# Who splits the weight blocks of a two-layer-block kernel: GpSimd in turn with ScalarE and VectorE, or nearly all on ScalarE and VectorE

### What is the reference?

```python
x = first_block(x, ...)                      # attention, pooling, stick-breaking attention, w_out
for i in range(2):                           # second block
    mix = mlstm_mixer(x, ...) if i == 0 else swa_sink_attention(x, positions, k_sh, v_sh, ...)
    x = layer_norm(DEEPNORM_ALPHA * x + mix, mix_ln_g[i], mix_ln_b[i])
    x = layer_norm(DEEPNORM_ALPHA * x + squared_relu_mlp(x, mlp_w_up[i], mlp_w_down[i]), mlp_ln_g[i], mlp_ln_b[i])
    x = x + jax.nn.sigmoid(x @ ple_w_gate[i] + ple_b_gate[i]) * (p[i] @ ple_w_proj[i])
```

### Which lines change?

GpSimd splits only the blocks at places 0 and 2; all other 84 blocks (43 before) are split by ScalarE and VectorE in block order. The points of the program at which they split ("all blocks up to this one") are the same, and so are the slots. The semaphores are renamed to match.

```diff
+POOL_SPLITS = (0, 2)
...
+        def splits(last, pooled=False):
+
+            return len([i for i in range(last + 1) if (i in POOL_SPLITS) == pooled])
...
-            for i in range(0, len(SPLIT), 2):
+            for n, i in enumerate(POOL_SPLITS):
                 slot, raw = split_free(pool, i)
                 pool.tensor_tensor(HOLD[:, 1 + slot:2 + slot], HOLD[:, 0:1], HOLD[:, 0:1], ALU.add)
                 pool.tensor_scalar(WB_hi[:, slot, :], raw, 1.0, 1.0, ALU.mult, ALU.mult).then_inc(w_hi, 1)
-                pool.wait_ge(w_hi, N_BLOCKS + i // 2 + 1)
-                pool.tensor_tensor(WB_lo[:, slot, :], raw, WB_hi[:, slot, :].bitcast(F32), ALU.subtract).then_inc(even_split, 1)
+                pool.wait_ge(w_hi, N_BLOCKS + n + 1)
+                pool.tensor_tensor(WB_lo[:, slot, :], raw, WB_hi[:, slot, :].bitcast(F32), ALU.subtract).then_inc(pool_split, 1)
...
-                pe.wait_ge(odd_split if i % 2 else even_split, i // 2 + 1)
+                pe.wait_ge(pool_split if i in POOL_SPLITS else wide_split, splits(i, i in POOL_SPLITS))
...
             def split_hi(last):
 
-                for i in range(odd_at[0], len(SPLIT), 2):
+                for i in range(next_split[0], len(SPLIT)):
                     if SPLIT[i] > last:
                         return
...
+                    if i not in POOL_SPLITS:
+                        slot, raw = split_free(act, i)
+                        hold()
+                        act.activation(WB_hi[:, slot, :], raw, ACT.Copy).then_inc(wide_hi, 1)
+                    next_split[0] = i + 1
...
             def split_lo(last):
 
-                for i in range(odd_at[0], len(SPLIT), 2):
+                for i in range(next_split[0], len(SPLIT)):
                     if SPLIT[i] > last:
                         return
...
+                    if i not in POOL_SPLITS:
+                        slot, raw = i % W_SLOTS, wide_raw(SPLIT[i])
+                        dve.wait_ge(wide_hi, splits(i))
+                        dve.tensor_tensor(WB_lo[:, slot, :], raw, WB_hi[:, slot, :].bitcast(F32),
+                                          ALU.subtract).then_inc(wide_split, 1)
+                    next_split[0] = i + 1
```

More of the change, by code:

```diff
@@ L398, in build @@
         xt_own, xt_back, xb_hi, xb_lo = sem("xt_own"), sem("xt_back"), sem("xb_hi"), sem("xb_lo")
-        even_split, odd_hi, odd_split = sem("even_split"), sem("odd_hi"), sem("odd_split")
+        pool_split, wide_hi, wide_split = sem("pool_split"), sem("wide_hi"), sem("wide_split")
         hb_hi, eb_hi, eb_lo = sem("hb_hi"), sem("eb_hi"), sem("eb_lo")
@@ L1820, in split_hi @@
             def split_hi(last):
-                for i in range(odd_at[0], len(SPLIT), 2):
+                for i in range(next_split[0], len(SPLIT)):
                     if SPLIT[i] > last:
                         return
[L1825 to L1830, removed]
+                    if i not in POOL_SPLITS:
[3 more added lines that the diff above has]
+                    next_split[0] = i + 1
+            next_split = [0]
             def back_hi(half, source):
```

### What did one profiled run look like?

The page is one execution under the profiler, slowest core; times in us unless marked ns, Lnnn a source line. Parts: engine busy times, 40 slices in busy tenths (PEclk is TensorE's granted clock), DMA queues, the critical chain, the costliest instruction groups (busy, mean ns, idle before and its releaser), DMA issues.

```text
span 794.1 us, 9591 instructions; the slowest of 8 cores (787.2 to 794.1 us)
## 1 busy us (share of the span) xinstructions
PE 758.6 (96%) x3806; PEld 520.8 (66%) x3806; DVE 377.6 (48%) x484; ACT 254.5 (32%) x481; POOL 419.0 (53%) x320
## 2 busy tenths in 40 slices
PE   8999999999999997899999788999999999989996
PEld 5888888767787886788997454666556454533332
DVE  5474784374854147500047687775433585220002
ACT  5132431564893033410224232433222343211101
POOL 4876667501443748857843575997899571000000
PEclk8999999999999999999999899999999899799999
DMA  8333232200201323322491644654566747689995
GB/s 282 136 108 105 81 104 84 86 22 1 80 27 56 104 79 107 107 94 91 151 325 47 240 148 171 213 212 175 205 233 234 267 154 270 208 345 301 338 349 218
DMA packets 24417, 130.20 MB, mean 164 GB/s; under 512 B 3971, under 2 KB 4531, under 8 KB 12979
## 3 DMA queue, kind: packets, MB, share of 16 engines
q1 hardware_dynamic: 23696, 127.53, 46.6%
q10 hardware_dynamic: 678, 2.08, 0.8%
HBM read 129.28 MB, written 0.26 MB: 163 GB/s over the span
## 4 chain that ended last, share of the span: by engine, by line
PE 80%; DVE 10%; DMA 5%; ACT 4%; issue 0%; SPq 0%; DVEq 0%; ACTq 0%
PE PS L1211 16%; PE PS L1193 12%; PE PS L784 5%; PE PS L785 5%; PE PS L786 5%; DMA RING_LAST<-in_wide_weights 4%; PE PS L809 3%; PE PS L811 3%; PE PS L810 3%; PE PS L895 2%; PE PS L1143 2%; DVE WB_lo L2435 2%; PE PS L893 1%; PE PS L894 1%; PE PS L945 1%; DVE XB_lo L2491 1%
## 5 line engine op out<-in xcount | busy, mean ns | idle before, releaser
L687 POOL TENSOR_TENSOR W_lo<-W_raw,W_hi 128x1024 fp32r<-128x1024 f32 x62 | 155.5, 2507 | 5.2
L684 POOL TENSOR_TENSOR HOLD<-HOLD 1x1 f32<-1x1 f32 x62 | 15.6, 251 | 159.1 <-PE PS L1016 63.5
L784 PE MATMUL PS<-A_hi,W_hi 128*128 128x512 f32 (+1 forms) x264 | 95.6, 362 | 1.9 <-POOL W_lo L687 1.8
L785 PE MATMUL PS<-A_hi,W_lo 128*128 128x512 f32 (+1 forms) x264 | 95.0, 360 | 0.0
L786 PE MATMUL PS<-A_lo,W_hi 128*128 128x512 f32 (+1 forms) x264 | 94.9, 360 | 0.0
L685 POOL TENSOR_SCALAR W_hi<-W_raw 128x1024 fp32r<-128x1024 f32 x62 | 64.9, 1047 | 0.0
L701 POOL TENSOR_TENSOR HOLD<-HOLD 1x1 f32<-1x1 f32 x43 | 27.6, 642 | 70.4 <-PE PS L1193 66.5
L784 PEld LDWEIGHTS PS<-A_hi,W_hi 128*128 128x128 f32 x264 | 50.3, 190 | 11.6 <-issue 3.5
L786 PEld LDWEIGHTS PS<-A_lo,W_hi 128*128 128x128 f32 x264 | 50.3, 190 | 7.5
L785 PEld LDWEIGHTS PS<-A_hi,W_lo 128*128 128x128 f32 x264 | 50.2, 190 | 7.2
L704 POOL TENSOR_TENSOR WB_lo<-RING_OWN,WB_hi 128x1024 fp32r<-128x1024 f32 x17 | 45.9, 2702 | 1.4
(11 more groups left out here) (440 smaller groups left out, 1654.6 us busy)
## 6 DMA issues: line engine op xcount, KB each, us to landing
W_raw<-in_weights SPq DMA_DIRECT2D x62, 512.0 KB, 3.9
RING_OWN<-in_wide_weights SPq DMA_DIRECT2D x27, 1024.0 KB, 6.8
RING_LATE<-in_wide_weights SPq DMA_DIRECT2D x25, 1024.0 KB, 6.1
RING_LAST<-in_wide_weights SPq DMA_DIRECT2D x11, 1024.0 KB, 16.8
W_raw<-in_wide_weights SPq DMA_DIRECT2D x9, 1024.0 KB, 7.3
MIXED<-in_wide_weights SPq DMA_DIRECT2D x8, 1024.0 KB, 8.3
RING_MORE<-in_wide_weights SPq DMA_DIRECT2D x8, 1024.0 KB, 11.4
X<-in_x SPq DMA_DIRECT2D x4, 512.0 KB, 8.4
```

Source lines behind the costliest of these rows:

```text
L687: pool.tensor_tensor(W_lo[:, s, :], W_raw[:, r, :], W_hi[:, s, :].bitcast(F32), ALU.subtract).then_inc(w_lo, 1)
L784: pe.matmul(PS[:, bank, at], W_hi[:, slot, w], hi[:, kk, at], start=first, stop=False)
L785: pe.matmul(PS[:, bank, at], W_lo[:, slot, w], hi[:, kk, at], start=False, stop=False)
```

### What were the times without the change?

| what | value |
|---|---|
| time, median of 3 runs | 796.26 us (795.46 to 799.1) |
| profiled execution: its time / span of the slowest core | 795.92 us / 794.1 us |
| busy share of the span: PE, DVE, ACT, POOL | 96%, 48%, 32%, 53% |
| chain that ended last, by engine | PE 80%, DVE 10%, DMA 5%, ACT 4% |
| TensorE busy, 440 to 500 us (norm after `out2`, `up00`, start of `up01`) | 49.66 of 60 us |
| TensorE busy, 500 to 600 us (rest of `up`, most of `down0`) | 100 of 100 us |
| TensorE waits for a WB_lo of L2435 (back products, L1193) | 6.6 us in 3 waits |
| one odd split on ScalarE (L1569 and L1827, in the chain) | 0.20 + 0.96 us |
| one WB_lo of L2435 on VectorE, least / most | 1.21 / 3.40 us |

### What was predicted before the run?

TensorE was taken to bound the long rounds, with the chain through VectorE around the two norms. About 8 us at the first norm and 2 us at the second sum to 10 us: 786 us, between 780.5 and 792.5.

### Did it help?

The edit saved 1.3% of the run time.

The changed kernel took 785.57 us (median of 4 runs, 785.01 to 788.3), the kernel before 795.94 us beside it: a ratio of 0.9868, with a 95% interval of 0.9833 to 0.9903. It is faster by 10.4 us, inside the forecast range and 0.4 us from the forecast of 786 us. All ratios in this document leave out the executions in which one die of the chip ran at a lower clock than the other.

A forecast was written before the change was run, and what follows sets the result against it.

The forecast's parts named there:

- Long rounds: 500 to 610 us: TensorE bounds at 2.33 us a block, ScalarE (1.16) and VectorE (1.23) keep up, so no gain.
- First norm: Around the norm after `out2`, where the chain runs through VectorE: about 8 us gained with GpSimd's splits gone.
- first stall: After the first norm, VectorE loses two slow XB_lo and a cast; TensorE's next back products start about 2.8 us earlier.
- slow matmuls behind it: 18 matmuls took 5.98 us against 4.3 at the steady rate; about 1.7 us should return.
- second stall: After `up00`, the angles' steps shrink to 0.2 us each and the squares shorten: about 3.5 us.
- Second norm: VectorE frees 5 us, but two splits stand in series and TensorE waited only about 1.2 us: 2 us, with shorter gate product.
- Tail: Layer 1's tail was expected to move up unchanged.
- strongest way to the other side: Splits waiting for slots delay norms and activations; 2.4 us at each of some ten round boundaries: about 810 us; slower overall 0.06.

### Why was the prediction right in the end, and where its steps were off?

**The main cause.** GpSimd's splits had held up VectorE's instructions in the 40 us behind the first norm, the layer norm after the first eight weight blocks (`out2`), where the chain that sets the end runs through VectorE. TensorE stood twice without work there, 2.67 and 2.54 us, until VectorE had finished the split of a block, and its matmuls were slow behind each of these stalls. Followed on one core, 10.5 us were gained between the first product of `out2` and the start of the long rounds (the rest of `up`, and `down0`), and 12.1 us in all before the tail (layer 1, up to the last weight transfer). Three runs show it. With the 6 even blocks around the first norm put back on GpSimd the ratio to the kernel before was 0.9998, nothing gained; with 24 even blocks of the long rounds put back it was 0.9882, the gain kept; and with GpSimd running the instructions of those 6 splits on constants, so that nobody waited for its result, it was 1.0069. A 128x128 subtraction took 0.29 us alone and 2.51 us when it began 0.04 us behind GpSimd's. That the wait was for GpSimd's late result is ruled out as the main cause by the last of these runs.

**The mechanism is GpSimd's reading of SBUF.** The prediction said only that the two engines wait for each other. When GpSimd filled memory at the same places, and read none, the subtractions stayed at 0.29 us and the ratio was 0.9908. The Trainium skill, SBUF — State Buffer, "Who interferes with whom", says that a VectorE instruction with two SBUF inputs contends with a GpSimd instruction that reads SBUF and not with one that only writes it, and that whoever issues first gets the shared ports for the whole instruction. The traces agree in both: the subtraction of 2.51 us ended 0.15 us behind GpSimd's, those beside fills took 0.29 us, and a 1x1 addition on GpSimd, 0.18 us alone, took 2.43 us when it began during VectorE's subtractions. The same section says that casts can enter two-port modes and contend with GpSimd in them; here they took 0.77 us under fills and 0.22 us alone.

**Long rounds, forecast: nothing.** Right: 0.03 us over 115 us. ScalarE and VectorE need 1.2 us each a block and TensorE takes 2.33 us.

**First norm, forecast 8 us, measured 10.5 us.** The forecast had three terms. The first stall was forecast at 2.8 us and was worth 2.84. The slow matmuls behind it were forecast at 1.7 us and gave 1.73. The second stall, behind the steps that compute the angles for the window attention, was forecast at 3.5 us and was worth 2.57: this term was mis-sized, as it went by what VectorE would save, and TensorE had been without work for only 2.54 us there. Left out were 3.4 us. Of these, 1.86 us came from the slow matmuls behind the second stall: six took 2.55 us before and 1.38 after, the next 16 took 4.26 and 3.58. The windows of these two pieces, before and then after (length, busy time of each engine, then granted clock, DMA share, GB/s), show why:

```profile
487.43:489.98 2.55, 2.55 (x8) 1.55 (x10) 2.55 (x1) 0.00 (x0) 2.17 (x1) 0.59 0.09 35
489.98:494.24 4.26, 4.26 (x17) 1.24 (x17) 2.50 (x3) 1.15 (x2) 0.00 (x0) 0.84 0.68 246
```

```profile
480.30:481.63 1.33, 1.33 (x8) 0.83 (x8) 0.89 (x3) 1.15 (x2) 0.00 (x0) 1.00 0.79 320
481.63:485.21 3.58, 3.58 (x17) 1.05 (x17) 2.37 (x2) 1.15 (x2) 0.00 (x0) 1.00 0.67 275
```

The granted clock was 0.59 and 0.84 on average, so part of each stretch ran at the lower level, 1.2 GHz, behind 2.54 us without work; after the change both stretches stand at 1.00. Another 0.56 us came from the products with the core's own tokens right behind the norm (granted clock 0.76 before, 0.86 after). The last 0.96 us were gained in the norm itself: a split ahead of it took VectorE 1.23 us in place of 2.91 and one of its small steps 0.16 in place of 0.80, but that split began 1.35 us later.

**Second norm (the one after `down0`), forecast 2 us, measured 1.6 us.** Right in mechanism and near in size: TensorE's wait there for VectorE, 1.35 us, is gone.

**Tail, forecast: moves up unchanged.** This step missed. On the core followed, the last weight transfer landed only 9.95 us earlier where TensorE had been 12.08 us earlier: 2.1 us given back. In the mean of 8 cores the tail, from the first score of the window attention to the last product, grew from 105.2 to 106.5 us. In the stretch the DMA engines were busy 89% of the time before and after, and the chain shows that the transfers, not TensorE, set the end. That the gain ahead of it is what lengthened the tail is not shown: in the three runs above and the one with the fills, on another chip, it lasted 106.2 to 107.5 us, shortest in the one that gained nothing and longest in the slowest of them. The cause stays open.

**How the sum came out.** 10.5 + 1.6 − 2.1 = 10.0 us on that core; 8 + 2 was forecast. A term 2.5 us too small and a loss of 2.1 us that was not forecast cancelled, so the closeness of the number is luck; the place, the mechanism and the direction are not. The core's spans differ by 8.4 us, since its first part happened to run 1.5 us longer in the profiled execution after. The prediction's strongest way to the other side, splits that wait for slots and hold back the norms, showed only at the two norms: the last split ahead of each began about 1.4 us later, since ScalarE now waits there until TensorE is through with one more block. TensorE waits for no WB_lo (the second part of a split block) in the kernel after, against 6.6 us in three waits before.

### What carries over to other kernels?

In these traces an instruction of VectorE that was held up by GpSimd's reading showed not as a wait but as a long duration: compare the longest and shortest instance of one form on VectorE, and look at what GpSimd was reading when the long ones began. Moving work from GpSimd to VectorE can then shorten VectorE's busy time (377.6 to 362.9 us here, with 41 instructions more). Here it paid only where the chain runs through VectorE: with 6 of the 41 blocks put back nothing of the gain was left, with 24 others put back it stayed. Value a stall by the time for which TensorE has no work, not by what the other engine saves, and count the slow matmuls that follow it. Ask before adding up gains whether the stretch that comes last is bound by something the change does not touch.

### What did the runs show of the hardware that was not expected?

The hold-up has no regard for size: a cast of 128x2 took 2.32 us and a step of the angles on 128x16 took 2.25 us, against 0.17 us alone, while VectorE's instructions that read PSUM (the norm's statistics, 0.6 us each) kept their length beside GpSimd. The cores also differed more with it: the second part took 248.5 to 256.4 us over the 8 cores before and 241.3 to 242.3 us after, and, on the other chip, 248.5 to 259.0 us with the 6 even blocks around the first norm put back and 248.4 to 251.3 us with the 24 of the long rounds put back.
